# The addition into the merged tile moves from VectorE to GpSimd, with two buffers for the product

### Which function is being tuned?

```python
merged = jax.nn.sigmoid(m_a) * (y_a @ p['w_pa']) + jax.nn.sigmoid(m_b) * (y_b @ p['w_pb'])
x = x + gate * (merged @ p['w_o'])
```

### What was edited?

The addition leaves VectorE's program and goes into a new function of GpSimd's. The product is written to two buffers by turns; VectorE waits, before it writes one, for the addition two tiles earlier. The start of `pe_wo` waits for GpSimd's last addition. The weight loads that GpSimd issues are placed among its additions: the last blocks of part 1 at the start of blocks 0 and 1, `w_o` block 0 at the start of block 3, and `w_o` blocks 1 to 3 by the call that stood there before, now behind `pool_merge`.

```diff
-    tAb = r("tAb", 512, F32)
+    tAb = [r("tAb0", 512, F32), Region(225440)("tAb1", 512, F32)]
...
+    s_madd = stream("mg_add")
...
             else:
-                if q > 32:
-                    dve.wait_ge(s_mv, l, "add", q - 1)
-                s_mv.inc(dve.on(dve.i.tensor_tensor(tAb[:], SG[q % 2][:], ps2[:], ALU.mult), s_ma, l, part, b, oc2, tt), l, part, b, oc2, tt)
-                s_mv.inc(dve.on(dve.i.tensor_tensor(mg[:, o:o + 512], mg[:, o:o + 512], tAb[:], ALU.add), s_mv, l, part, b, oc2, tt), l, "add", q)
+                if q >= 34:
+                    dve.wait_ge(s_madd, l, q - 2)
+                s_mv.inc(dve.on(dve.i.tensor_tensor(tAb[q % 2][:], SG[q % 2][:], ps2[:], ALU.mult), s_ma, l, part, b, oc2, tt), l, part, b, oc2, tt)
...
+    def pool_merge(l):
+        for q, (part, b, oc2, tt) in enumerate(MERGE):
+            if part == 0:
+                continue
+            if oc2 == 0 and tt == 0:
+                if b < 2:
+                    pool_w("m1", l, b + 2)
+                elif b == 3:
+                    pool_w("wo", l, 0)
+            o = (b * 2 + oc2) * T + tt * 512
+            s_madd.inc(pool.on(pool.i.tensor_tensor(mg[:, o:o + 512], mg[:, o:o + 512], tAb[q % 2][:], ALU.add), s_mv, l, part, b, oc2, tt), l, q)
...
-                        pe.wait_ge(s_mv, l, "add", 63)
+                        pe.wait_ge(s_madd, l, 63)
...
+            pool_merge(l)
             pool_w("wo", l, 3)
```

### Where does the old version spend its time?

The page is one execution under the profiler, slowest core; times in us unless marked ns, Lnnn a source line. Parts: engine busy times, 40 slices in busy tenths (PEclk is TensorE's granted clock), DMA queues, the critical chain, the costliest instruction groups (busy, mean ns, idle before and its releaser), DMA issues.

```text
span 1550.8 us, 20906 instructions; the slowest of 8 cores (1536.8 to 1550.8 us)
## 1 busy us (share of the span) xinstructions
PE 1128.4 (73%) x7553; PEld 629.6 (41%) x7648; DVE 993.2 (64%) x1461; ACT 634.7 (41%) x1074; POOL 117.9 (8%) x175
## 2 busy tenths in 40 slices
PE   0224487937877676999899767926976678999995
PEld 0012276424443453444344356404443454444442
DVE  5989925984554677889976824984545564235455
ACT  2338313343656554233332643343656553222222
POOL 2016000020000002000000000000000000000000
PEclk9855579968998656999999979967998657999998
DMA  9926989394121210255649869201120300349114
GB/s 168 181 37 100 155 182 188 41 108 91 25 34 23 47 34 0 51 95 128 105 75 242 182 175 125 28 7 62 25 34 18 51 18 1 42 73 234 19 55 163
DMA packets 171316, 132.68 MB, mean 86 GB/s; under 512 B 52624, under 2 KB 145360, under 8 KB 170960
## 3 DMA queue, kind: packets, MB, share of 16 engines
q1 hardware_dynamic: 84656, 90.34, 23.1%
q0 software_dynamic: 86560, 41.00, 22.6%
HBM read 132.76 MB, written 39.55 MB: 111 GB/s over the span
## 4 chain that ended last, share of the span: by engine, by line
PE 55%; DVE 24%; ACT 9%; issue 8%; DMA 2%; another core or an unknown queue 0%; DVEq 0%; SPq 0%; ACTq 0%
PE ps L1745 11%; PE ps L1209 7%; PE ps L1803 6%; PE ps L1747 5%; PE ps L1060 4%; PE ps L1348 4%; PE ps L1341 4%; PE ps L741 2%; PE ps L1288 2%; DVE p L876 2%; DVE p L871 1%; PE ps L1115 1%; DVE E L1189 1%; DVE T L1160 1%; DVE T L1158 1%
## 5 line engine op out<-in xcount | busy, mean ns | idle before, releaser
L1745 PE MATMUL ps<-hT,wbf 128*128 128x512 bf16 x995 | 242.0, 385 | 24.1 <-DVE tAb L1777 10.5
L1760 ACT ACTIVATE sg<-ps 128x512 f32<-128x512 f32 x128 | 76.3, 597 | 257.9 <-PE ps L1747 247.9
L1745 PEld LDWEIGHTS ps<-hT,wbf 128*128 128x128 bf16 x1024 | 98.5, 99 | 145.2 <-issue 34.9
L1803 PE MATMUL ps<-mg,wbf 128*128 128x512 bf16 x502 | 114.5, 387 | 7.2 <-DVE mg L1778 4.7
L1209 PE MATMUL ps<-hT,wbf 128*128 128x512 bf16 x500 | 110.0, 379 | 2.6 <-issue 1.9
L496 POOL DMA_DIRECT2D wbf<-w_in x42 | 37.1, 888 | 821.1 <-PE ps L1747 336.4
L1773 DVE TENSOR_TENSOR mg<-sg,ps 128x512 bf16<-128x512 f32 x64 | 43.9, 686 | 81.4 <-ACT sg L1760 79.9
L741 PE MATMUL ps<-sq,onesD 128*128 128x512 bf16 x92 | 31.5, 490 | 68.1 <-ACT sq L736 68.0
L1803 PEld LDWEIGHTS ps<-mg,wbf 128*128 128x128 bf16 x512 | 50.6, 99 | 70.6 <-issue 13.1
L1777 DVE TENSOR_TENSOR tAb<-sg,ps 128x512 f32<-128x512 f32 x64 | 43.9, 687 | 52.7 <-ACT sg L1760 51.2
L1209 PEld LDWEIGHTS ps<-hT,wbf 128*128 128x128 bf16 x512 | 49.9, 98 | 62.2 <-issue 2.3
(11 more groups left out here) (232 smaller groups left out, 2173.0 us busy)
## 6 DMA issues: line engine op xcount, KB each, us to landing
wbf<-w_in POOLq DMA_DIRECT2D x32, 512.0 KB, 7.9
wbf<-w_mod POOLq DMA_DIRECT2D x24, 512.0 KB, 18.5
xt<-x SPq DMA_DIRECT2D x4, 2048.0 KB, 43.8
tb_gt<-GTc SPq DMA_DIRECT2D x16, 512.0 KB, 5.3
tb_bt<-stg SPq DMA_DIRECT2D x32, 256.0 KB, 3.1
Bt<-tb_bt SPq DMA_DIRECT2D x2, 4096.0 KB, 17.1
GT<-tb_gt SPq DMA_DIRECT2D x16, 512.0 KB, 5.2
xo<-x SPq DMA_DIRECT2D x4, 2048.0 KB, 21.0
```

Of the source, the lines that this page charges most:

```text
L1745: pe.i.matmul(b1[:], wm[:, kt, oc2 * 128:(oc2 + 1) * 128], hTs(kt, tt * 512, 512), start=(kt == 0), stop=(kt == 7))
L1760: s_ma.inc(act.i.activation(SG[q % 2][:], PS[(q % 2) * 2][:], AF.Sigmoid), l, part, b, oc2, tt)
L1803: mm = pe.i.matmul(PS[q % 6][:], wv[oc // 2][:, kt, (oc % 2) * 128:(oc % 2 + 1) * 128], mg[:, kt * T + tt * 512: kt * T + (tt + 1) * 512], ...
```

### How long did it take before?

| what | value |
| --- | --- |
| time of the kernel, median of 3 runs | 1555.8 us (1551.13 to 1556.12) |
| span of the profiled execution, slowest core | 1550.8 us |
| spans of the 8 cores | 1536.8 to 1550.8 us |
| TensorE busy | 1128.4 us (73%) |
| VectorE busy | 993.2 us (64%) |
| ScalarE busy | 634.7 us (41%) |
| GpSimd busy | 117.9 us (8%) |
| chain that ended last | PE 55%, DVE 24%, ACT 9%, issue 8%, DMA 2% |
| part 1 of the merge, layer 0 | 714.5 to 820.3 us |
| part 1 of the merge, layer 1 | to 1468.3 us |
| GpSimd, one cast of 128x128, f32 to bf16 | 292 ns |
| GpSimd, one memset of 128x128 f32 / of 128x1 f32 | 206 ns / 100 ns |

### Faster or slower?

Slower: a run takes 3.6% more time than it did.

The changed kernel takes 1605.78 us (median of 4 runs, 1603.9 to 1623.56), the kernel before 1554.33 us (median of 4): a ratio of 1.0363, with a 95% interval of 1.0312 to 1.0415. It is slower by 51.5 us. The times and intervals of all kernels here leave out executions in which the cores of one die showed a lower granted clock and took longer.

The account below looks back on a forecast made before the run. In merge part 1 the prediction took TensorE to set layer 1's pace and VectorE to be tighter in layer 0. Its terms: 1555.8 - 9 + 12 + 25 = 1584 us, 8 times in 10 between 1570 and 1598.

Parts of the forecast that it names:

- Layer 1, forecast +12 us: Before layer 1's w_o matmuls: third late load lands about 11 us after the first issue; with the slower addition, about +12 us.
- Layer 0, forecast +25 us net: Before layer 0's w_o matmuls: third block lands some 30 us after the last addition beside xo loads; a few us return.
- Part 1 of layer 0, forecast -9 us: Merge part 1, layer 0: taking additions off VectorE returns about 9 us of TensorE's 10.5 us idle time.
- GpSimd keeps up, 1 to 2 us an addition: Merge part 1: a 128x512 addition takes 1 to 2 us, under the tiles' pace, adding about 1 us per merge end.
- The rival that was priced at 1558 us: No change: layer 0's w_o loads take 11 us, part 1 loses all idle time, later clock drop; within 0.3%, chance 5%.

### Why was the prediction right in direction and too small?

**The cause of the 51.5 us.** The change put the loads of `w_o` blocks 1 to 3 behind GpSimd's last addition, and TensorE waits for all four blocks before its first matmul by `w_o`. The stretch from the last addition's start to that matmul grew from 0.9 to 40.5 us in layer 0 and from 0.8 to 12.5 us in layer 1, together by 51.3 us. With the additions left on GpSimd and only these loads moved back ahead, the kernel took 1554.63 us, 1.0012 of the kernel before; with the additions back on VectorE and only the loads late, it took 1603.89 us. So the cost lies in the order of GpSimd's program; its arithmetic is worth about 2 us of it.

**Layer 1, forecast +12 us: right.** Two loads that had landed 2.7 us apart on quiet queues gave 11 us from the first issue for a third. The third, issued 1.8 us after the first, landed 9.1 to 10.1 us after its own issue on seven cores and 12.3 us after it on the core of the page, and the gap grew by 11.7 us at the median core.

**Layer 0, forecast +25 us net (30 us until the third block landed, a few us given back): this step failed by its size, and it is what put the time outside the range.** The gap grew by 39.6 us and the matmuls behind it by 1.6 us, so +41.2 us. The mechanism, sharing with three xo loads of 2 MB, was right: with those xo loads held back until `w_o` was there, the gap fell to 14.3 us. The size was wrong in both halves. The trace before had two weight loads landing 22.0 and 30.8 us after their issues, the second taking 8.8 us more than the first; carried on, a third would have taken nearly 40 us, but the forecast set it beside the second. Measured on the core of the page, the three landed 27.3 to 35.3 us after their own issues, the last issued 1.8 us after the first; the gaps of the eight cores were 38.0 to 43.2 us. And nothing was given back: no run shows the few us, since before the change VectorE never waited for xo among these matmuls, so an earlier xo was worth nothing; instead the matmuls took 1.6 us longer, as the first 15 of them ran at 422 ns each (6.33 us for 15), at a granted clock of 0.50 behind the long idle stretch.

**Part 1 of layer 0, forecast -9 us: this step failed.** The prediction took VectorE's 22.1 us of additions away, expected most of TensorE's 10.5 us of waiting for the product to go with them, and left every other operation as it was. TensorE waited 12.5 us instead (each on the slowest core of its kernel). The 41 table operations of 128x1024 that VectorE runs in this stretch went from 50.1 to 68.8 us in sum on the same core, many from 1.22 to 2.07 us each, and GpSimd's additions from 1.16 to 2.07 us beside them. So of 22.1 us only 3.4 were freed, and the stretch took 106.9 us instead of 105.9. With the additions left out altogether and none on GpSimd, the table operations summed to 50.0 us. The gain of 9 us was there to be had: on cores whose granted clock stood at 1.00 in this stretch, it took 104.1 and 105.1 us before, 94.8 us with the additions left out and 106.4 to 107.6 us with them on GpSimd. With the additions on VectorE and only the weight loads late it took 104.1 us, so the loads have no part in this.

**GpSimd keeps up, 1 to 2 us an addition: right**, 1.16 us alone, 2.07 us beside table operations, under the 2.6 us from one addition to the next in layer 1 (31 steps in 80.3 us). In layer 1, where TensorE sets the pace, part 1 took 81.0 us in both kernels.

**The sum.** Forecast were -9 + 12 + 25 = +28 us; the same three terms measured +1.0, +11.7 and +41.2, or +53.9 us at the median core, against 51.5 us for the time of the kernel. The range, up to 1598 us, missed the time by 8 us. With +41.2 us for layer 0's wait the sum would have been 1600 us, outside the range; with +1.0 us for part 1 alone, 1594 us, inside it. The rival that was priced at 1558 us (the loads of layer 0 through in 11 us despite the xo traffic, part 1 rid of its idle time, and a later clock drop) does not come out of its terms, which give 1555.8 - 10.5 + 12 + 11 = 1568 us and leave the drop without a price; the gap of 40.5 us rules it out.

**What stays open.** At the same granted clock part 1 of layer 0 took 2 to 3 us longer than before, although VectorE was freed of 3.4 us in sum. No run isolates why; the trace shows only that TensorE's waits for the product grew (from 9.1 to 11.2 us, each on a core with the clock at 1.00), that VectorE waited for no addition there, and that the slowed table operations stand among the products.

### What carries over to other kernels?

GpSimd issued the three `w_o` loads at 818.67 us, as its last addition ended, and not before. So before an engine that issues loads is given arithmetic, list which loads then stand behind that arithmetic and who waits for them, and issue them at the first point where their buffers are free. To size a late load, look at what other traffic is under way at that very moment, and carry the growth from one landing to the next on to the last one that is waited for. Before work moves from VectorE to GpSimd, count which of VectorE's remaining operations have both inputs in SBUF: here those grew by 18.7 of the 22.1 us that had moved, while the product, with one input in PSUM, kept its 0.68 us.

### What did the runs show of the hardware that was not expected?

VectorE's operations on two SBUF tiles and GpSimd's additions did not slow each other by a share: in the changed kernel a 1.22 us operation took up to 2.19 us and a 1.16 us addition up to 2.15 us, not far from the 2.38 us of both together. TensorE's granted clock fell while it waited for the weights. In stretches of after (us; busy time and number of PE, PEld, DVE, ACT, POOL; PE clock, DMA share, GB/s):

```profile
812.00:820.00 8.00, 4.03 (x19) 1.65 (x17) 4.16 (x7) 1.19 (x2) 4.75 (x5) 1.00 0.66 187
...
830.00:856.00 26.00, 0.00 (x0) 0.01 (x1) 0.00 (x0) 0.00 (x0) 0.00 (x0) 0.50 1.14 205
856.00:862.00 6.00, 5.98 (x15) 2.15 (x16) 0.75 (x1) 0.00 (x0) 0.00 (x0) 0.50 1.11 150
862.00:880.00 18.00, 18.00 (x85) 8.20 (x84) 11.44 (x12) 5.51 (x5) 0.00 (x0) 1.00 0.32 111
```

It stood at 1.00 (2.4 GHz) with TensorE at work, at 0.50 (1.2 GHz) through the idle stretch, and was still there while the first 15 matmuls ran; behind them the row has 1.00 again. The DMA share of the row of the idle stretch is 1.14, at 205 GB/s: transfers were under way all through the wait.
